# Query-key products of seven attention maps: the hi x hi and lo x hi terms in one 128-row pass from stacked operands

**Trace summary.** One profiled execution on the slowest core, in us unless ns is written; L12 is line 12 of the kernel. 1 busy time (PEld: TensorE's weight loads), 2 busy tenths in 40 slices (PEclk: granted clock), 3 DMA queues, 4 the chain that ended last, 5 costly groups with the idle time before them and its releaser, 6 DMA issues.

```text
span 1910.8 us, 21285 instructions
## 1 busy us (share of the span) xinstructions
PE 1888.8 (99%) x8721; PEld 1561.5 (82%) x8721; DVE 1020.6 (53%) x1279; ACT 795.0 (42%) x1061; POOL 228.2 (12%) x258
## 2 busy tenths in 40 slices
PE   9999999999999999999999999999999999999997
PEld 7888888888888788888888888888878888888885
DVE  5444444357355666664444344655565777774335
ACT  5323222246444656442322323556564444443234
POOL 2000001201300111130000023101004100000212
PEclk9999999999999999999999999999999999999999
DMA  4422322342241222423232222322213323223231
GB/s 167 158 99 90 109 91 97 114 144 99 74 147 66 77 92 85 144 95 104 89 100 99 100 99 89 121 67 67 74 38 110 100 88 109 90 95 105 98 111 55
DMA packets 51937, 188.98 MB, mean 99 GB/s; under 512 B 6568, under 2 KB 6824, under 8 KB 50944
## 3 DMA queue, kind: packets, MB, share of 16 engines
q1 hardware_dynamic: 46656, 166.22, 25.8%
q0 software_dynamic: 4176, 19.82, 3.0%
q10 hardware_dynamic: 1008, 1.58, 0.2%
HBM read 179.18 MB, written 11.03 MB: 100 GB/s over the span
## 4 chain that ended last, share of the span: by engine, by line
PE 94%; DVE 3%; ACT 2%; issue 1%; DMA 0%; DVEq 0%; ACTq 0%
PE psum L1733 93%; ACT at L800 1%; DVE wl L1139 1%; DVE zv L1136 0%; ACT wh L800 0%; PE psum L2116 0%; DVE x L1133 0%; DMA wraw<-in_w_ffn 0%; DVE vl L1139 0%; DVE at L1494 0%; DVE mg L1133 0%; DVE sl L1139 0%; ACT L796 0%; DVE us L1133 0%; ACT us L800 0%
## 5 line engine op out<-in xcount | busy, mean ns | idle before, releaser
L1733 PE MATMUL psum<-xh,wh 128*128 128x512 f32 x1760 | 694.0, 394 | 1.6 <-DVE xl L1136 0.8
L1733 PE MATMUL psum<-xh,wl 128*128 128x512 f32 x1760 | 685.3, 389 | 0.0
L1733 PE MATMUL psum<-xl,wh 128*128 128x512 f32 x1760 | 685.1, 389 | 0.0
L1139 DVE TENSOR_TENSOR wl<-wraw,wh 128x1024 fp32r<-128x1024 f32 (+1 forms) x314 | 401.1, 1285 | 398.1 <-ACT wh L800 397.0
L800 ACT ACTIVATE wh<-wraw 128x1024 fp32r<-128x1024 f32 (+1 forms) x314 | 325.6, 1047 | 361.6 <-PE psum L1733 359.7
L1733 PEld LDWEIGHTS psum<-xh,wh 128*128 128x128 f32 x1760 | 330.4, 188 | 77.6 <-issue 9.3
L1733 PEld LDWEIGHTS psum<-xl,wh 128*128 128x128 f32 x1760 | 330.5, 188 | 69.9 <-issue 2.9
L1733 PEld LDWEIGHTS psum<-xh,wl 128*128 128x128 f32 x1760 | 330.4, 188 | 69.5
L1592 POOL TENSOR_TENSOR ssq<-x 128x512 f32<-128x512 f32 x5 | 5.2, 1040 | 714.1 <-DVE x L1218 454.0
L1733 PE MATMUL psum<-wh,xh 128*128 128x512 f32 (+1 forms) x256 | 88.3, 345 | 0.4 <-ACT zv L800 0.4
L1733 PE MATMUL psum<-wh,xl 128*128 128x512 f32 (+1 forms) x256 | 86.0, 336 | 0.0
(11 more groups left out here) (307 smaller groups left out, 2216.0 us busy)
## 6 DMA issues: line engine op xcount, KB each, us to landing
wraw<-in_w_ffn SPq DMA_DIRECT2D x86, 512.0 KB, 3.2
wraw<-in_w_down SPq DMA_DIRECT2D x44, 512.0 KB, 3.2
wraw<-in_w_up SPq DMA_DIRECT2D x44, 512.0 KB, 3.4
wraw<-in_w_qg SPq DMA_DIRECT2D x28, 512.0 KB, 3.3
wraw<-in_w_att SPq DMA_DIRECT2D x24, 512.0 KB, 3.2
wraw<-in_w_dn SPq DMA_DIRECT2D x22, 512.0 KB, 3.3
wraw<-in_w_zu SPq DMA_DIRECT2D x16, 512.0 KB, 3.2
wraw<-in_w_zv SPq DMA_DIRECT2D x8, 512.0 KB, 3.6
```

Source lines behind the costliest of these rows:

```text
L1139: return e.tensor_tensor(dst, src, hi.bitcast(F32), ALU.subtract)
L1733: return e.matmul(dst, lhsT, rhs, start=start, stop=stop, skip_group_check=skip)
```

**Timings so far.**

- measured, 3 runs: 1913.11, 1914.20, 1914.75 us; median 1914.2
- profiled execution: 1912.57 us, its span 1910.8 us
- TensorE busy: 1888.8 us (99%), 8721 matmuls; weight load 1561.5 us (82%)
- VectorE, ScalarE, GpSimd busy: 1020.6 (53%), 795.0 (42%), 228.2 (12%)
- DMA: 188.98 MB, mean 99 GB/s
- chain that ended last: PE 94%, DVE 3%, ACT 2%, issue 1%

**Reference program.**

```python
def stick_breaking_attention(q, k, v):          # 8 heads
    z = jnp.einsum('bhqd,bhkd->bhqk', q_blk.astype(jnp.float32), kf) * scale
    log_beta = jax.nn.log_sigmoid(z)
    ...
def differential_attention(q, k, v, lam, rel_bias):   # 8 maps, two to a head
    logits = jnp.einsum('bhqd,bhkd->bhqk', q_blk.astype(jnp.float32), kf) * scale + bias[None]
    logits = jnp.where(causal, logits, -jnp.inf)
    probs = jax.nn.softmax(logits, axis=-1).reshape(B, H, 2, Q_BLOCK, S)
```

**Patch.** Seven of the sixteen maps (both of pairs 1 and 3, the second of pairs 2, 4 and 5) get stacked operands of 128 rows: the stationary tile has the hi part in one half of the partitions and the lo part in the other, the moving tile has the other operand's hi part in both. SyncE's queue copies them within SBUF, four copies of 64 partitions x 512 a map, into the idle parts of x (xr is the same memory as fp32r) and of R1, ssq and ssg (rr). The product of such a map is then a first pass of four 128-row matmuls (hi x hi and lo x hi at once, over all four targets), and a second of four 64-row matmuls (hi x lo). The other nine maps stay as they are.

```diff
     eps5 = sb("eps5", [128, 1])
     rcs = sb("rcs", [128, 4, 4])
     sb("pad", [128, 88])
-    x = sb("x", [128, 8, 512])
+    xs_ = ExitStack()
+    x = sb("x", [128, 8, 512], F32, xs_)
+    xs_.close()
+    xr = sb("xr", [128, 8, 512], F32R)
     xh = sb("xh", [128, 8, 512], F32R)
     xl = sb("xl", [128, 8, 512], F32R)
     wraw = sb("wraw", [128, 3, 1024])
     wh = sb("wh", [128, 3, 1024], F32R)
     wl = sb("wl", [128, 3, 1024], F32R)
     R = sb("R", [128, 512])
-    R1 = sb("R1", [128, 512])
-    ssq = sb("ssq", [128, 512])
-    ssg = sb("ssg", [128, 512])
+    rs_ = ExitStack()
+    R1 = sb("R1", [128, 512], F32, rs_)
+    ssq = sb("ssq", [128, 512], F32, rs_)
+    ssg = sb("ssg", [128, 512], F32, rs_)
+    rs_.close()
+    rr = sb("rr", [128, 3, 512], F32R)
     ones = sb("ones", [128, 128])
     onesr = sb("onesr", [128, 128], F32R)
     ident = sb("ident", [128, 128])
@@ -581,6 +587,13 @@
 
 
 
+    STACK = {1: (xr[:, 2, :], xr[:, 3, :], xr[:, 6, :], xr[:, 7, :]), 2: (None, None, xr[:, 6, :], xr[:, 7, :]),
+             3: (xr[:, 5, :], rr[:, 0, :], rr[:, 1, :], rr[:, 2, :]), 4: (None, None, xr[:, 6, :], xr[:, 7, :]),
+             5: (None, None, rr[:, 1, :], rr[:, 2, :])}
     def sig(name, **emits):
         return Sig(sem(name), plan, **emits)
 
@@ -610,6 +623,8 @@
     s_tb = sem("s_tb")
     s_misc, s_bif, s_spill, s_mg, s_p = (sem(n) for n in ("s_misc", "s_bif", "s_spill", "s_mg", "s_p"))
     s_mgb = [sem(f"s_mgb{j}") for j in range(8)]
+    s_st = {(n, b): sem(f"s_st{n}{b}") for n in STACK for b in range(2) if STACK[n][2 * b] is not None}
     s_back = [sem(f"s_back{i}") for i in range(2)]
     s_b8 = [sem(f"s_b8{i}") for i in range(2)]
     s_out = [sem(f"s_out{j}") for j in range(8)]
@@ -764,6 +779,9 @@
         def load(u):
             e.dma_start(wraw[:, u % 3, :], units[u]).then_inc(s_w[u % 3], 16)
 
+        def copy(dst, src):
+            return e.dma_start(dst.bitcast(F32), src.bitcast(F32))
         for kind, *a in plan:
             if kind == "init":
                 for j in range(8):
@@ -776,6 +794,28 @@
                     (u := a[0] if kind == "split" else a[0] - 2) + 3 < NU:
                 e.wait_ge(*wl_done(u))
                 load(u + 3)
+            elif kind == "aqev" and a[0] in STACK and a[1] == 1:
+                n = a[0]
+                q = aq[:, slot_of[n], :, :]
+                (sh_, sl_), mh = ((q[:, 0, :], q[:, 1, :]), q[:, 2, :]) if n % 2 else ((q[:, 2, :], q[:, 3, :]), q[:, 0, :])
+                up, dn = slice(0, 64), slice(64, 128)
+                e.wait_ge(*aq_d.at(n, 1))
+                e.wait_ge(s_spill, 32)
+                if n == 2:
+                    e.wait_ge(*D_p.at(1, "q12"))
+                elif n == 4:
+                    e.wait_ge(*S_p.at(2, 1, "q0"))
+                elif n == 5:
+                    e.wait_ge(*D_p.at(3, "q12"))
+                    e.wait_ge(*S_p.at(4, 1, "q0"))
+                for b in range(2):
+                    st, mv = STACK[n][2 * b:2 * b + 2]
+                    own, other = (up, dn) if b == 0 else (dn, up)
+                    if st is not None:
+                        copy(st[own, :], sh_[own, :]).then_inc(s_st[n, b], 16)
+                        copy(st[other, :], sl_[own, :]).then_inc(s_st[n, b], 16)
+                        copy(mv[own, :], mh[own, :]).then_inc(s_st[n, b], 16)
+                        copy(mv[other, :], mh[own, :]).then_inc(s_st[n, b], 16)
             elif kind == "last":
                 for n, j in enumerate(END_ORDER):
                     if n % 2:
@@ -2048,10 +2088,20 @@
                         e.wait_ge(*av_d.at(0, 0, 3))
                     else:
                         e.wait_ge(*nm_a.at("R1"))
+                    if (n, b) in s_st:
+                        st, mv = STACK[n][2:]
+                        e.wait_ge(s_st[n, b], 64)
+                        for i in (1, 3, 2, 0):
+                            mm(ps[:, OFF[i]:OFF[i] + 512 - 128 * i], st[:, 128 * i:128 * i + 128], mv[:, 128 * i:512],
+                               i != 3, False, True)
                     for i in (1, 3, 2, 0):
-                        t = mm3(ps[:, OFF[i]:OFF[i] + 512 - 128 * i], q[pp, 2, 128 * i:128 * i + 128],
-                                q[pp, 3, 128 * i:128 * i + 128], q[pp, 0, 128 * i:512], q[pp, 1, 128 * i:512],
-                                i != 3, True, skip=True)
+                        if (n, b) in s_st:
+                            t = mm(ps[:, OFF[i]:OFF[i] + 512 - 128 * i], q[pp, 2, 128 * i:128 * i + 128],
+                                   q[pp, 1, 128 * i:512], False, True, True)
+                        else:
+                            t = mm3(ps[:, OFF[i]:OFF[i] + 512 - 128 * i], q[pp, 2, 128 * i:128 * i + 128],
+                                    q[pp, 3, 128 * i:128 * i + 128], q[pp, 0, 128 * i:512], q[pp, 1, 128 * i:512],
+                                    i != 3, True, skip=True)
                         if i in (2, 0):
                             t.then_inc(S_p.sem, 1)
                 elif s == 5:
@@ -2098,10 +2148,20 @@
                         e.wait_ge(*head_free(head_before["D", n]))
                     else:
                         e.wait_ge(*D_d.at(n, "r02"))
+                    if (n, m) in s_st:
+                        st, mv = STACK[n][2 * m:2 * m + 2]
+                        e.wait_ge(s_st[n, m], 64)
+                        for i in (3, 0, 1, 2):
+                            w = 128 * (i + 1)
+                            mm(ps[:, ROFF[i]:ROFF[i] + w], st[:, 128 * i:128 * i + 128], mv[:, 0:w], i != 2, False, True)
                     for i in (3, 0, 1, 2):
                         w = 128 * (i + 1)
-                        t = mm3(ps[:, ROFF[i]:ROFF[i] + w], q[pp, 0, 128 * i:128 * i + 128],
-                                q[pp, 1, 128 * i:128 * i + 128], q[pp, 2, 0:w], q[pp, 3, 0:w], True, True)
+                        if (n, m) in s_st:
+                            t = mm(ps[:, ROFF[i]:ROFF[i] + w], q[pp, 0, 128 * i:128 * i + 128], q[pp, 3, 0:w], False,
+                                   True, True)
+                        else:
+                            t = mm3(ps[:, ROFF[i]:ROFF[i] + w], q[pp, 0, 128 * i:128 * i + 128],
+                                    q[pp, 1, 128 * i:128 * i + 128], q[pp, 2, 0:w], q[pp, 3, 0:w], True, True)
                         if i in (3, 2):
                             t.then_inc(D_p.sem, 1)
                 elif s == 7:
```

**Outcome.** New time over old: 0.998, so close to no change.

| | before | with the change |
|---|---|---|
| measured, medians of 17 runs each, taken together | 1913.42 us | 1910.04 us |
| ratio | | 0.998, 95% interval 0.9974 to 0.9987 |
| span of the profiled execution | 1910.8 us | 1908.6 us |

The change makes the kernel 3.4 us faster. Ratios compare fast executions alone; of the nine of the kernel in which the second pass runs over 128 rows, one took 10769 us and is left out of its ratio. The difference of the two profiled spans is only 2.2 us, because the profiled execution of after happens to be 1.2 us behind by 31 us after its start, long before the first changed instruction.

A forecast was written before the change was run, and what follows sets the result against it. TensorE was taken to bound the attention stage. Seven terms of 0.585 us save 4.1 us, less 0.3 us for waits and row change and 0.2 us for other engines' chains: 3.6 us off 1914.2, so 1910.6 us, range 1909.4 to 1912.6 us.

The forecast's parts named there:

- TensorE bounds the stage, and what leaves its queue comes off the end nearly one for one: Attention stage: TensorE busy 49.53 of 50 us around the changed products, longest wait 1.7 us, so removed work shortens the kernel.
- One term of a map is worth 0.585 us: Seven changed maps: each loses one matmul of each size, 0.585 us with 128 columns at 0.06 us; 4.1 us in all.
- A map pays for going from 128 rows to 64 and back, and the change keeps one such trip: Ends of each map's product: 0.445 us put down to the row change, kept once per map with 128-row matmuls first.
- 0.3 us for waits on the copies and for a change of rows that hides less: Changed maps: 0.3 us taken off for new semaphore waits and a row change between the passes that may hide less.
- 0.2 us for chains of the other engines: Attention stage: 0.2 us taken off because other engines' chains now have less matmul time over them.
- The way to the other side, late copies: Seven changed maps: copies land late or delay weights, TensorE waits 1 us in each, 1917.1 us; chance of slower 0.05.

**Why the prediction was right, and which of its terms were off.**

The main cause of the measured outcome: in each of seven maps the change takes four of twelve matmuls out of TensorE's queue, and TensorE is what this stage waits for, so a map takes 1.79 us and not 2.43 us from the start of the matmul ahead of it to the start of the one behind it. That is 7 x 0.64 = 4.5 us. TensorE's waits at the transposes of two differential heads grew from 1.5 to 2.5 us in all and gave 1.0 us back. 3.5 us remain, and 3.4 us were measured (ratio 0.998, interval 0.9974 to 0.9987), with 1910.04 us for the 1910.6 us forecast. The forecast set out from 1914.2 us, the median of three runs; that of seventeen is 1913.42 us.

- **TensorE bounds the stage, and what leaves its queue comes off the end nearly one for one.** Right for five of the seven maps; the other two kept only 0.14 us each of their 0.64 us (below). With copies and waits in place and the products as before, the time was that of the kernel before (ratio 0.9998, 0.9989 to 1.0008); with the matmuls taken out, it fell.

- **One term of a map is worth 0.585 us.** Too small; it is 0.64 us. The error lies in the 128-column matmul, which was estimated at 0.06 us from the rate of the wider ones. Narrow matmuls don't all keep that rate. In the kernel with the change, 128-column matmuls of another step start so:

```profile
1242.66 0.22 PE L1773 MATMUL psum<-ah,onesn 128*128 128x128 f32 x1
1242.72 0.28 PE L1773 MATMUL psum<-al,onesn 128*128 128x128 f32 x1
1242.83 0.27 PE L1773 MATMUL psum<-ah,tri 128*128 128x128 f32 x1
1242.94 0.28 PE L1773 MATMUL psum<-al,tri 128*128 128x128 f32 x1
```

  The first, behind a wide matmul, is followed after 0.06 us, the others after 0.11 us. Of three in a row the change removes one that costs 0.11 us. Seven times 0.055 us is 0.4 us of the sum, 4.5 for 4.1. (The 0.12 us for 256 columns was read at 1331.24 us of the kernel before, which is in front of the first product of pair 4 and not of the second of pair 3; the distance is the same elsewhere.) The Trainium skill, "TensorE: Matmul & The Clock Gate", section "Back-to-back issue gap", says that in a stream of weight loads and matmuls both together set the spacing, and has about 81 ns for 128 columns. These rows show neither a first nor a later one at that distance, but 0.06 and 0.11 us, and the sum goes by them.

- **A map pays for going from 128 rows to 64 and back, and the change keeps one such trip.** Right. The prediction put 0.445 us on it, which was too much: 0.1 us of that belongs to the narrow matmuls, and the runs show 0.35 to 0.39 us a trip. With the two matmuls of each target side by side a map took 1.05 us longer for three more trips, and the kernel became 3.3 us slower than before the change (ratio 1.0018, 1.0008 to 1.0028). With the second pass on 128 rows, so with no trip, it took 0.39 us less, the matmul behind it included. The Trainium skill, "TensorEngine Tiling (Array Packing)", section "Key Properties", says "Mode switching requires drain"; the trace agrees, since at each change the next weight load starts together with its own matmul and not under the one ahead, and between 512-column matmuls it has been idle for 0.35 us on the way from 128 rows to 64. The order that the change chose, all 128-row matmuls first, is therefore what makes it a gain: the same matmuls in the other order are a loss.

- **0.3 us for waits on the copies and for a change of rows that hides less.** It isn't there. The stacked pass starts 0.23 us after the matmul ahead of it, the plain distance of 512 columns, and each of the seven maps is shorter by the whole 0.64 us.

- **0.2 us for chains of the other engines.** Too small by a factor of five: 1.0 us. The transposes of a differential head wait for its softmax on VectorE and ScalarE, and they already waited before the change, 1.5 us over two heads. Whatever is saved on TensorE between the head's second product and its transposes is then mostly waited for. The second product has a part of its own in it. VectorE begins with the widest target of a product, whose last matmul was the third of twelve and is now the fifth of eight, behind the whole stacked pass. VectorE's first read of it in pair 1, before and after the change:

```profile
1258.00 0.69 DVE L1494 CUSTOM_DVE_ANT_0 at<-psum,b 128x512 f32<-128x512 f32 x1 [1.94 <-PE psum L1733]
```

```profile
1258.76 0.69 DVE L1534 CUSTOM_DVE_ANT_0 at<-psum,b 128x512 f32<-128x512 f32 x1 [1.60 <-PE psum L1773]
```

  The products began at 1256.89 and 1257.40 us, so the read starts 1.36 us and not 1.11 us after its product: the whole product ends sooner, but its first result comes later. No run parts this share of the wait from that of the shorter TensorE work. With the second products of pairs 1 and 3 alone put back, the waits were 1.5 us again, and the stretch from the first changed product to the first product behind the last changed one was only 0.28 us longer, for 1.28 us more of TensorE's work. So these two of the seven maps bring 0.14 us each, and the other five 0.64 us. And with the transposes moved behind more projection matmuls the waits fell to 0.2 us and the kernel took 1907.38 us, 5.9 us less than before the change; 1.3 us of that is wait that the kernel before had too.

- **The way to the other side, late copies.** It didn't happen. They landed 2.3 us after their issue in the median, the last four began 8.4 us ahead of their product, and the copies without the new products cost nothing that the trace shows.

That the forecast of 3.6 us stands so near the 3.4 us measured is in part luck: the saving was put 0.4 us too low, 0.3 us were taken off for waits that didn't come, and the other engines' chains took 0.8 us more than was put on them.

**What to carry to other kernels.**

Where TensorE bounds a stage, cost a removed matmul by the distance of starts that its own kind shows (narrow ones behind each other are dearer than their columns say), and group matmuls of the same row count, so that TensorE goes from one count to the other as seldom as possible. Then look at where TensorE already waits for a chain that its own product starts: time saved between that product and that wait is mostly given back, unless the waiting step is moved later in the plan at the same time. When a product is made in passes over all its targets, the last target is ready sooner but the first one later.

**What the runs showed of the hardware.**

- A trip from 128-row to 64-row matmuls and back costs TensorE 0.35 to 0.39 us at full clock, whether it lies between a stage's own matmuls or those of another. Around a product of the kernel before it shows in three places: 0.32 us and not 0.23 us from the matmul ahead, a weight load that was idle for 0.25 us before the matmul behind, and 0.33 us and not 0.23 us from that one to the next.
- In the profiled executions before and after the change alike the granted clock drops to its lower level (1.2 GHz) for some microseconds between 1400 and 1440 us, after TensorE has waited for ScalarE. In those with the targets side by side and with the second pass on 128 rows it didn't. Rows of these 40 us by engine, the granted clock being third from the end, after the change, with the targets side by side, and with the second pass on 128 rows:

```profile
1400.00:1440.00 40.00, 38.15 (x188) 30.05 (x187) 20.46 (x48) 25.38 (x51) 3.76 (x13) 0.96 0.12 40
```

```profile
1400.00:1440.00 40.00, 37.98 (x195) 29.70 (x195) 23.85 (x57) 26.25 (x53) 2.69 (x9) 1.00 0.08 27
```

```profile
1400.00:1440.00 40.00, 37.99 (x191) 29.68 (x190) 21.30 (x43) 23.53 (x42) 3.79 (x13) 1.00 0.15 53
```

  What decides it was not tried. All three waited 1.7 us for ScalarE there. The drop costs 1.2 us: from the start of the first product behind the last changed one to that of the last product of all are 35.6 us before and after the change and 34.4 us in the other two. Most of this is lost again further on, so that from the same start to the end of the span the kernels take 514.0 us (before and after), 513.6 us (targets side by side) and 513.8 us (second pass on 128 rows). The comparison of before and after isn't touched, and the stretch over the changed products lies ahead of it.
